# The last residual step of a transformer layer, moved into the final down-projection slabs

## The edit

In the last column block (`cb == 3`) the kernel no longer writes the block to `y2s` and does not read it back: VectorE puts it directly where the residual step will read it. After slab 0 of that block the residual input of tiles 0 to 3 is loaded over the 16 chunks just used, and the first 1536 columns of `y2s` of tiles 0 and 1 are loaded into the ring slot just used; after slab 1 the same is done with `y2s` of tiles 2 and 3 and the residual input of tiles 4 to 7. During the last slab the residual step of tile t-1 is issued behind the eviction of tile t, for t from 1 to 4. After the last slab the first 1536 columns of tiles 4 to 7 are loaded over chunks 32 to 43, on the SyncE and ScalarE queues in turn, and these tiles are finished. The scale-and-add of a tile is two instructions, of 1536 and of 512 columns, in place of one of 2048, and writes into the residual tile.

```diff
+        def carve_slot(n_slab, tiles):
+            i = n_slab % NSLOT
+            tr.retire([slot_bufs[i]])
+            base = ring_t.off + i * SLOT_ELEMS * 2
+            for j, t in enumerate(tiles):
+                zb = tr.buf(f"z012_{t}")
+                zv = sb.f32(base + j * 8192, 1536)
+                dma(SP, zv, y2s[t * 128:(t + 1) * 128, 0:1536], [y2_d[t]], [zb], zb)
+                z012[t] = (zv, zb)
+                z3[t] = (sb.f32(base + j * 8192 + 6144, 512), tr.buf(f"z3_{t}"))
+
+        def prefetch_x1(tiles):
+            inh = {}
+            for ab in act_b:
+                _merge(inh, ab.w)
+                _merge(inh, ab.r)
+            for t in tiles:
+                fb = Buf(f"fx{t}", inherit=inh)
+                fv = sb.f32(act_t.off + t * D * 4, D)
+                dma(ACT, fv, x1s[t * 128:(t + 1) * 128, :], [x1_d[t]], [fb], fb)
+                fxs[t] = (fv, fb)
+
+        def final_tile(t):
+            fx, fxb = fxs[t]
+            zv, zb = z012[t]
+            z3v, z3b = z3[t]
+            sbt = ss2b[t]
+            r = rs2[:, t:t + 1]
+            op(DVE, [sbt], [sbt], lambda: nc.vector.tensor_reduce(out=r, in_=ss2[:, t, :], axis=mybir.AxisListType.X, op=ALU.add))
+            op(DVE, [sbt], [sbt], lambda: nc.vector.tensor_scalar(out=r, in0=r, scalar1=1.0 / D, scalar2=EPS, op0=ALU.mult, op1=ALU.add))
+            op(ACT, [sbt], [sbt], lambda: nc.scalar.activation(out=r, in_=r, func=AF.Sqrt))
+            op(DVE, [sbt], [sbt], lambda: nc.vector.reciprocal(out=r, in_=r))
+            op(DVE, [sbt, zb], [fxb], lambda: nc.vector.scalar_tensor_tensor(
+                out=fx[:, 0:1536], in0=zv, scalar=r, in1=fx[:, 0:1536], op0=ALU.mult, op1=ALU.add))
+            op(DVE, [sbt, z3b], [fxb], lambda: nc.vector.scalar_tensor_tensor(
+                out=fx[:, 1536:2048], in0=z3v, scalar=r, in1=fx[:, 1536:2048], op0=ALU.mult, op1=ALU.add))
+            dst = yp_d[t * 128:(t + 1) * 128, :] if t < 4 else ys_d[(t - 4) * 128:(t - 3) * 128, :]
+            dma(POOL if t % 2 == 0 else SP, dst, fx, [fxb], [], fxb, is_output=True)
...
+                        if not last:
+                            i = ysc[0] % 4
+                            ysc[0] += 1
+                            op(DVE, [bankB[t], gn2_b[t // 4]], [ys_b[i]], lambda: nc.vector.tensor_tensor(
+                                out=ys_v[i], in0=banks_t[t][:, :], in1=gn2_v[t // 4][:, cb * 512:(cb + 1) * 512], op=ALU.mult))
+                            dma(SP, y2s[t * 128:(t + 1) * 128, cb * 512:(cb + 1) * 512], ys_v[i], [ys_b[i]], [y2_d[t]], ys_b[i])
+                        else:
+                            if t >= 4:
+                                z3[t] = (ys_v[t - 4], ys_b[t - 4])
+                            z3v, z3b = z3[t]
+                            op(DVE, [bankB[t], gn2_b[t // 4]], [z3b], lambda: nc.vector.tensor_tensor(
+                                out=z3v, in0=banks_t[t][:, :], in1=gn2_v[t // 4][:, cb * 512:(cb + 1) * 512], op=ALU.mult))
+                            if 1 <= t <= 4:
+                                final_tile(t - 1)
                 ring_release()
+                if cb == 3 and kk == 0:
+                    prefetch_x1([0, 1, 2, 3])
+                    carve_slot(n_this, [0, 1])
                 if cb == 3 and kk == 1:
-                    inh = {}
...
-                    for t in range(8):
-                        fb = Buf(f"fx{t}", inherit=inh)
-                        fv = sb.f32(act_t.off + t * D * 4, D)
-                        dma(ACT, fv, x1s[t * 128:(t + 1) * 128, :], [x1_d[t]], [fb], fb)
-                        fxs.append((fv, fb))
-        ys_t.free()
-        ring_t.free()
...
-        for t in range(8):
-            fy, fyb, fx, fxb = fin[t]
-            dma(SP, fy, y2s[t * 128:(t + 1) * 128, :], [y2_d[t]], [fyb], fyb)
...
+                    carve_slot(n_this, [2, 3])
+                    prefetch_x1([4, 5, 6, 7])
...
+        for t in range(4, 8):
+            zb = Buf(f"z012_{t}", inherit=inh)
+            zv = sb.f32(act_t.off + 32 * 2048 + (t - 4) * 6144, 1536)
+            dma(SP if t % 2 == 0 else ACT, zv, y2s[t * 128:(t + 1) * 128, 0:1536], [y2_d[t]], [zb], zb)
+            z012[t] = (zv, zb)
+        for t in range(4, 8):
+            final_tile(t)
```

More of the change, by code:

```diff
@@ L1110, in build_program @@
         y2_d = [Buf(f"y2d{t}") for t in range(8)]
+        fxs = [None] * 8
+        z012 = [None] * 8
+        z3 = [None] * 8
+        act_inh = {}
+        def carve_slot(n_slab, tiles):
[34 more added lines that the diff above has]
+            dma(POOL if t % 2 == 0 else SP, dst, fx, [fxb], [], fxb, is_output=True)
         for cb in range(4):
@@ L1113, in build_program @@
                 slab_b, view = ring_next(("wd", cb, kk))
+                n_this = ring["consumed"] - 1
+                last = (cb == 3 and kk == 2)
                 for t in range(8):
@@ L1121, in build_program @@
                     if kk == 2:
-                        i = ysc[0] % 4
-                        ysc[0] += 1
                         jv, jb = jq()
@@ L1126, in build_program @@
                             out=jv, in_=banks_t[t][:, :], func=AF.Square, accum_out=ss2[:, t, cb:cb + 1]))
-                        op(DVE, [bankB[t], gn2_b[t // 4]], [ys_b[i]], lambda: nc.vector.tensor_tensor(
-                            out=ys_v[i], in0=banks_t[t][:, :], in1=gn2_v[t // 4][:, cb * 512:(cb + 1) * 512], op=ALU.mult))
-                        dma(SP, y2s[t * 128:(t + 1) * 128, cb * 512:(cb + 1) * 512], ys_v[i], [ys_b[i]], [y2_d[t]], ys_b[i])
+                        if not last:
[12 more added lines that the diff above has]
+                                final_tile(t - 1)
@@ L1142, in build_program @@
-        ys_t.free()
-        ring_t.free()
-        fin = []
-        for t in range(8):
-            ft = Tile(f"fin{t}", D * 4)
-            fin.append((ft.f32(D, 0), ft.buf("_y"), fxs[t][0], fxs[t][1]))
-        for t in range(8):
-            fy, fyb, fx, fxb = fin[t]
-            dma(SP, fy, y2s[t * 128:(t + 1) * 128, :], [y2_d[t]], [fyb], fyb)
[L1151 to L1165, removed]
+                    carve_slot(n_this, [2, 3])
+                    prefetch_x1([4, 5, 6, 7])
```

## The program it belongs to

```python
def ffn_residual(x, shift, scale, gate, P):
    h = rms_norm(x, P['n_ffn_pre']) * (1 + scale) + shift
    y = (jax.nn.silu(h @ P['w_gate']) * (h @ P['w_up'])) @ P['w_down']
    return x + gate * rms_norm(y, P['n_ffn_post'])
```

## Where the time went without the edit

| | |
|---|---|
| time, median of 2 runs | 2299.95 us (2278.3 and 2321.6) |
| time of the profiled execution | 2277.39 us |
| its span, slowest core (core 7) | 2276.1 us |
| spans of the 8 cores | 2265.5 to 2276.1 us |
| TensorE busy | 1979.0 us, 87% of the span |
| VectorE busy | 455.3 us, 20% |
| ScalarE busy | 356.2 us, 16% |
| DMA traffic over the span | 258.76 MB, 114 GB/s on average |
| share of the chain that ended last | TensorE 83%, DMA 6%, VectorE 4%, ScalarE 3% |
| down-projection matmuls (L1118) | 1408, 304.1 us busy, 379 ns each |

### One profiled run, no edit

The page is one execution under the profiler, slowest core; times in us unless marked ns, Lnnn a source line. Parts: engine busy times, 40 slices in busy tenths (PEclk is TensorE's granted clock), DMA queues, the critical chain, the costliest instruction groups (busy, mean ns, idle before and its releaser), DMA issues.

```text
span 2276.1 us, 23427 instructions; the slowest of 8 cores (2265.5 to 2276.1 us)
## 1 busy us (share of the span) xinstructions
PE 1979.0 (87%) x9280; PEld 920.9 (40%) x9280; DVE 455.3 (20%) x711; ACT 356.2 (16%) x663; POOL 140.0 (6%) x141
## 2 busy tenths in 40 slices
PE   2337999878998999999969699999999999999980
PEld 0124454432444444444444444444444443444430
DVE  0034111264143122121341300100001001000003
ACT  0045011145321100111132300000000001000000
POOL 1000000000000000000001000010000000000000
PEclk8667999979999999999989899999999999999995
DMA  9997697527776678873998655555566652746549
GB/s 150 192 203 103 90 141 122 97 38 107 109 113 97 93 109 116 121 118 58 193 223 119 129 74 74 75 74 75 79 80 80 80 81 37 123 73 120 102 150 330
DMA packets 245834, 258.76 MB, mean 114 GB/s; under 512 B 3936, under 2 KB 231264, under 8 KB 239840
## 3 DMA queue, kind: packets, MB, share of 16 engines
q0 software_dynamic: 228000, 195.31, 60.1%
q1 hardware_dynamic: 15424, 45.19, 6.1%
q10 hardware_dynamic: 2304, 16.78, 2.2%
HBM read 419.00 MB, written 29.36 MB: 197 GB/s over the span
## 4 chain that ended last, share of the span: by engine, by line
PE 83%; DMA 6%; DVE 4%; ACT 3%; issue 2%; another core or an unknown queue 2%; SPq 0%; ACTq 0%; POOL 0%; DVEq 0%; POOLq 0%
PE bank L669 43%; PE bank L1118 13%; PE bank L677 12%; DMA big<-w_ada 4%; PE bank L484 3%; PE bank L964 3%; PE bank L936 3%; DMA big<-y2s 1%; PE bank L543 1%; DVE big L788 1%; PE bank L765 1%; DMA y2s<-big 1%; PE bank L540 1%; PE bank L493 1%
## 5 line engine op out<-in xcount | busy, mean ns | idle before, releaser
L669 PE MATMUL bank<-big 128*128 128x512 bf16 (+1 forms) x4608 | 990.8, 378 | 11.9 <-DVE big L569 8.6
L669 PEld LDWEIGHTS bank<-big 128*128 128x128 bf16 x4608 | 452.1, 98 | 547.0 <-issue 22.7
L1118 PE MATMUL bank<-big 128*128 128x512 bf16 x1408 | 304.1, 379 | 0.0
L677 PE MATMUL bank<-big 128*128 128x512 bf16 x1216 | 268.1, 383 | 4.4 <-DVE big L789 4.4
L1118 PEld LDWEIGHTS bank<-big 128*128 128x128 bf16 x1408 | 137.8, 98 | 166.5 <-issue 0.6
L484 PE MATMUL bank<-big 128*2 128x512 bf16 x384 | 97.8, 413 | 98.4 <-DMA big<-w_ada 98.4
L677 PEld LDWEIGHTS bank<-big 128*128 128x128 bf16 x1216 | 119.7, 99 | 151.0 <-issue 11.9
L1093 DVE TENSOR_TENSOR big<-bank,big 128x512 bf16<-128x512 f32 x88 | 60.8, 691 | 546.9 <-PE bank L669 546.9
L1092 ACT ACTIVATE big<-bank 128x512 f32<-128x512 f32 x88 | 52.6, 598 | 547.7 <-PE bank L669 547.7
L484 PEld LDWEIGHTS bank<-big 128*2 128x2 bf16 x384 | 32.6, 89 | 158.4 <-issue 121.1
L490 DVE COPY big<-bank 2x512 f32<-2x512 f32 x24 | 16.3, 678 | 352.4 <-PE bank L484 352.4
(11 more groups left out here) (130 smaller groups left out, 974.0 us busy)
## 6 DMA issues: line engine op xcount, KB each, us to landing
big<-w_ada POOLq DMA_DIRECT2D x24, 2048.0 KB, 28.0
big<-w_in POOLq DMA_DIRECT2D x18, 2048.0 KB, 26.3
big<-w_gate POOLq DMA_DIRECT2D x22, 1024.0 KB, 10.1
big<-w_up POOLq DMA_DIRECT2D x22, 1024.0 KB, 14.2
big<-w_o POOLq DMA_DIRECT2D x8, 2048.0 KB, 22.1
big<-w_down POOLq DMA_DIRECT2D x8, 2048.0 KB, 15.4
big<-xin SPq DMA_DIRECT2D x2, 4096.0 KB, 35.5
big<-xin SPq DMA_DIRECT2D x8, 1024.0 KB, 16.1
```

Source lines behind the costliest of these rows:

```text
L669: ins = nc.tensor.matmul(banks_t[bk][:, 0:ntok], lhsT=view[:, k, j * 128:(j + 1) * 128], rhs=rhsT[:, k, tok0:tok0 + ntok], start=(k == 0), ...
L677: ins = nc.tensor.matmul(banks_t[bk][:, 0:ncol], lhsT=lhsT_all[:, k, tok0:tok0 + 128], rhs=view[:, k, 0:ncol], start=(k == 0), stop=(k == ...
L1118: ins = nc.tensor.matmul(banks_t[t][:, :], lhsT=actT[:, r0 + k, t * 128:(t + 1) * 128], rhs=view[:, k, :], start=(kk == 0 and k == 0), sto ...
```

## Expected

The prediction took the tail to be bound by bytes: 9.9 MB after the last matmul, 28 us, plus about 5 us make some 33 against 65, so 32 us off 2278 gives 2246 us, with 2234 to 2268 holding 8 times in 10.

## On the chip

Run time went down by 1.2%.

The changed kernel takes 2252.92 us (median) against 2281.13 us of the kernel before in the same measurement; the ratio of the undisturbed executions is 0.9877, with a 95% interval of 0.9863 to 0.9892. On 2277 us that is 28 us less (25 to 31).

The account below looks back on a forecast made before the run.

Parts of the forecast that it names:

- The tail is bound by bytes, and the change takes bytes out of it: After the last matmul, the bytes remaining set the length; fewer bytes cut the tail from 65 to some 33 us.
- the idle stretch under the matmuls: Before the change, 28 us under the matmuls carry no traffic; half of the 8.4 MB residual loads move forward.
- the residual loads crowded the writes: In the kernel before, 8.4 MB of residual loads crowd the same 21 us in which the last block is written.
- Finished tiles are stored under the last slab: From 2190 to 2211 us, up to 4.2 MB of finished-tile stores join the queues, leaving 4.2 MB behind the last matmul.
- 9.9 MB at 351 GB/s, 28 us, and about 5 us at the ends: Behind the last matmul: 2.6 MB left over, 3.1 MB reads, 4.2 MB stores; plus read wait and last landing, some 33 us.
- lags, but ends its chain at about the same time: VectorE, at about 4 us a tile against 2.6 us of matmuls, falls behind yet finishes at about the same time.
- The way to a slower time: Strongest slower case: factors passed back and forth, tile 4's read held, eight tiles serial behind the matmuls at 9 us: 2283 us.

## Looking back

### Why the gain came nearly as forecast, and the tail stayed 6 us longer than forecast

**The main cause of the gain.** The kernel ran 28 us faster (ratio 0.9877, 0.9863 to 0.9892) because the tail, the time from a core's last matmul to its end, fell from 65.1 to 39.4 us on the mean of the eight cores, and by the tails the largest part of that is that the last block of 512 columns is no longer written to DRAM and read back. In the kernel before, the writes of that block shared the DMA engines with 8.4 MB of residual loads, and the first read of the scratch was issued 15.2 us behind the last matmul; it then fetched all 2048 columns of every tile. With the block kept on chip and every other part of the change undone, the tail was 49.6 us and the ratio 0.9912: 15.5 of the 25.7 us of tail, and 20 us of the time (12 to 28). Starting loads already in the 28 us in which the DMA engines had carried nothing is the second part: with these loads a slab later, and no tile finished early, the tail was 44.3 us and the ratio 0.9934, and with the loads early 37.4 us and 0.9873. By the tails that is 6.9 us; by the ratios it is about 14 us of the time, so that the ratios alone do not say which of the two parts is the larger. Reading tiles 0 to 3 from the scratch ahead of the last matmul took the mean tail from 49.6 to 44.3 us, and no gain in time is seen from it (0.9912 against 0.9934, intervals overlapping).

**"The tail is bound by bytes, and the change takes bytes out of it": right for the kernel before, and not for the changed one.** The forecast said that the idle stretch under the matmuls should carry loads, and that the residual loads crowded the writes. Both were seen. With the residual loads of four tiles moved into the idle stretch and nothing else changed, the wait from the last matmul to the first scratch read fell from 15.2 to 5.1 us, and the tail from 65.1 to 55.2 us (ratio 0.9964, 0.9946 to 0.9982). In the changed kernel the DMA engines are no longer full to the end, as the sum below shows.

**"Finished tiles are stored under the last slab": counted as a gain, and it was none.** With all eight tiles finished behind the last matmul, everything else as changed, the tail was 37.4 us and the ratio 0.9873, the same as with four of them finished early. Under the last slab VectorE needs 4.4 us a tile for eviction and scaling together, against 2.6 us of matmuls. So it runs behind, and the reads of tiles 4 to 7, which stand in queues behind work that waits for it, are issued 1.6 to 5.0 us late and compete with the stores of finished tiles. What is taken out of the tail in VectorE's work comes back as a wait of 11.6 to 16.2 us ahead of tile 4.

**"9.9 MB at 351 GB/s, 28 us, and about 5 us at the ends": the failed step.** The bytes were nearly right: the stretches behind the last matmul of core 1 carried 23 us at 282 GB/s and 19 us at 229 GB/s, together 10.8 MB. The rate was not. The sum treated the tail as one full stream, and said that VectorE "lags, but ends its chain at about the same time". In fact the two took turns: the reads landed while VectorE was idle, and then four tiles at 3.8 us each ran while DMA was 56% busy. The tail was 5.0 us until the read was issued, 18.3 us until tile 4's scaling began, 14.1 us of VectorE and 4.2 us of the last store: 41.6 us on core 1, and 39.4 us on the mean against the 33 forecast. With the store of tile 3 moved to another queue and the four reads issued at the last matmul, tile 4's first, the tail was 34.2 us with the same bytes to move, so this turn-taking was 5.2 of the 6.4 us that the forecast missed. With the reads of tiles 4 and 5 two slabs earlier in place of that, it was 30.4 us (ratio 0.9843, 0.9822 to 0.9864); the 1.6 MB that this takes out of the tail account for about 5 of the 9.0 us. By the tails the cause of the miss is shown from two sides; the ratio of the first of these runs (0.9863) cannot be told from that of the changed kernel.

A smaller part of the rate is something else. In the first 20 us behind the last matmul the DMA engines of the changed kernel were 99% busy on the mean of the eight cores and moved 291 GB/s, where the forecast had 351; that is worth about 3 us. It was much the same, 299 GB/s, in the run with the store moved and the tail of 34.2 us, so it is not what that run mended. Its cause is open.

The Trainium skill says, in "DMA: Bandwidth & Descriptors", section "Issuing engines are not separate DMA queues", that starting DMAs on several engines saves only the sequencer's time to issue them, which is usually small. The two reads on the SyncE queue took 0.81 us to issue, against 18.13 us until tile 4's had landed, which agrees; but where the reads stood was worth 5.2 us of tail, as one queue held a store that was waiting for VectorE.

**The way to a slower time**, in which tile 4's read is held behind the store of tile 3 and all tiles go one after the other at 9 us: the first half happened, 5.0 us, and the second did not. Behind the last matmul a tile took 3.8 us, of which the scaling is 1.82 and 0.75 us; the forecast had named no row for its 9 us.

**The numbers.** 2246 us was forecast with 2234 to 2268, and 2252.92 us was measured; the gain was forecast as 32 us and was 28.

**What stays open.** The split of the tail among the parts depends on the order in which they are undone: the early loads were worth 9.9 us of tail and 8 us of time alone in the kernel before, and 6.9 us of tail and about 14 us of time, together with two scratch reads, as a step of the changed one. How much of the 15.5 us is the wait for the writes, and how much the reads being a quarter shorter, was not taken apart. Nor was it tested how much of the 5.2 us comes from the reads being issued earlier, and how much from tile 4's being the first of them.

### What to carry to other kernels

When a kernel ends in an epilogue, measure the tail from the last matmul on each core, and cut it into the wait until the first read is issued, the transfers, the serial compute and the last store; a byte count gives the length only where DMA and compute run at the same time. The last piece of a result that needs a whole row should stay on chip, and everything already known should be loaded in the nearest stretch in which the DMA engines are idle. Keep a transfer that is urgent out of a queue in which a command ahead of it waits for a busy engine: moving compute under the matmuls gained nothing here, because it delayed just such reads (37.4 us of tail without it, 39.4 us with it, and 34.2 us with it and the reads put ahead of the backlog).

### What the runs showed of the hardware that was not expected

Full DMA engines did not mean one rate, not even within one execution of one kernel. From 2212 to 2220 us of its own span, behind its last matmul, the engines of core 2 of the changed kernel were 100% busy and moved 238 GB/s, and in the stretch of core 3 with the same times they were 101% busy (the profile's column can pass 1) and moved 344 GB/s. Here are core 2 and then core 3; the last two columns are the share and the rate:

```profile
2212.00:2220.00 8.00, 0.00 (x0) 0.00 (x0) 0.00 (x0) 0.00 (x0) 0.00 (x0) 0.50 1.00 238
2212.00:2220.00 8.00, 0.00 (x0) 0.00 (x0) 1.27 (x5) 0.20 (x1) 0.00 (x0) 0.50 1.01 344
```

Between runs core 1 shows it too: 98% and 282 GB/s in the changed kernel, 102% and 358 GB/s with the reads of tiles 4 and 5 moved forward; but as cores of one kernel differ as much, this is no proof of an effect of that move. Which mix of reads, stores and other cores' traffic makes the difference was not tested.

Taking turns between these two ScalarE functions brought no table load each time: in the changed kernel the sum of squares and the square root alternate from tile to tile, and from 2180 us to the end each core's trace has a single table load, ahead of the first root. Core 1:

```profile
2198.54 1.28 ACT L1146 ACT_TABLE_LOAD   x1 [1.20 <-DVE big L1145]
2199.84 0.20 ACT L1146 ACTIVATE big<-big 128x1 f32<-128x1 f32 x1
2199.94 0.58 ACT L1169 ACTIVATE big<-bank 128x512 bf16<-128x512 f32 x1
```

The Trainium skill, "ScalarE: Activation LUTs", section "Table sets: the hidden batching unit", says that tables are loaded as sets and not one by one for each function, and the section "What ACT_TABLE_LOAD costs" gives about 1283 ns for the load itself; the trace agrees, with 1.28 us for the load and no second one.
